# Second block of a two-block transformer kernel: activations kept by features, output weights stationary, outputs taken chunk by chunk, RMS factors behind the projections

**Trace summary.** The page is one execution under the profiler, slowest core; times in us unless marked ns, Lnnn a source line. Parts: engine busy times, 40 slices in busy tenths (PEclk is TensorE's granted clock), DMA queues, the critical chain, the costliest instruction groups (busy, mean ns, idle before and its releaser), DMA issues.

```text
span 3320.1 us, 45976 instructions
## 1 busy us (share of the span) xinstructions
PE 3137.9 (95%) x18020; PEld 2698.3 (81%) x18020; DVE 1988.0 (60%) x1814; ACT 972.5 (29%) x985; POOL 635.6 (19%) x628
## 2 busy tenths in 40 slices
PE   7999989999989999899998899899889999999899
PEld 3888879978868888688877698798878979888797
DVE  6654366657277433774338766675686656567644
ACT  1212122212122121211214343333533333343342
POOL 0210100114111010110101022122561202237020
PEclk9999999999999999899999999999989999999999
DMA  7533334322344333353333477586446859754464
GB/s 272 177 127 89 101 105 164 113 89 77 102 135 157 114 89 122 106 164 102 101 117 115 165 238 257 157 271 220 158 165 181 275 166 281 231 178 154 124 187 157
DMA packets 501035, 523.22 MB, mean 158 GB/s; under 512 B 15652, under 2 KB 432726, under 8 KB 500886
## 3 DMA queue, kind: packets, MB, share of 16 engines
q1 hardware_dynamic: 497720, 513.76, 48.2%
q0 software_dynamic: 3168, 7.36, 1.1%
HBM read 520.01 MB, written 1.05 MB: 157 GB/s over the span
## 4 chain that ended last, share of the span: by engine, by line
PE 80%; DVE 10%; ACT 3%; POOL 3%; issue 2%; DMA 2%; SPq 0%; DVEq 0%; ACTq 0%; POOLq 0%
PE ps L1730 43%; PE ps L1801 22%; PE ps L1770 7%; DVE wl L1034 2%; PE ps L1680 1%; ACT wh L708 1%; POOL wst L678 1%; PE ps L1716 1%; DVE x L1130 1%; PE ps L1833 1%; DMA wraw<-in_ffn_w_in 1%; POOL lnp L684 1%; ACT ptmp L739 1%; PE ps L1698 1%; DVE st L1157 1%
## 5 line engine op out<-in xcount | busy, mean ns | idle before, releaser
L1034 DVE TENSOR_TENSOR wl<-wraw,wh 128x2048 fp32r<-128x2048 f32 x341 | 852.6, 2501 | 685.2 <-ACT wh L708 678.2
L1730 PE MATMUL ps<-xh,wh 128*128 128x256 f32 (+1 forms) x3008 | 994.3, 331 | 23.1 <-DVE xl L1086 19.7
L1730 PE MATMUL ps<-xl,wh 128*128 128x256 f32 (+1 forms) x3008 | 989.3, 329 | 0.0
L1730 PE MATMUL ps<-xh,wl 128*128 128x256 f32 (+1 forms) x3008 | 989.2, 329 | 0.0
L708 ACT ACTIVATE wh<-wraw 128x2048 fp32r<-128x2048 f32 x341 | 652.3, 1913 | 617.2 <-PE ps L1801 574.6
L1730 PEld LDWEIGHTS ps<-xh,wh 128*128 128x128 f32 x3008 | 568.4, 189 | 84.7 <-issue 25.5
L1730 PEld LDWEIGHTS ps<-xl,wh 128*128 128x128 f32 x3008 | 568.0, 189 | 58.5
L1730 PEld LDWEIGHTS ps<-xh,wl 128*128 128x128 f32 x3008 | 568.3, 189 | 57.3
L1011 DVE SCALAR_TENSOR_TENSOR acc<-mraw,svec,acc 128x1024 f32<-128x1024 f32 x329 | 426.7, 1319 | 20.5 <-DMA mraw<-in_w_mod 7.9
L1801 PE MATMUL ps<-wh,hh 128*128 128x512 f32 x968 | 383.2, 396 | 1.7 <-DVE wl L1034 1.7
L1801 PE MATMUL ps<-wh,hl 128*128 128x512 f32 x968 | 382.9, 396 | 0.0
(11 more groups left out here) (338 smaller groups left out, 3057.4 us busy)
## 6 DMA issues: line engine op xcount, KB each, us to landing
wraw<-in_ffn_w_in SPq DMA_DIRECT2D x352, 512.0 KB, 5.1
wraw<-in_ffn_w_out SPq DMA_DIRECT2D x176, 512.0 KB, 4.2
mraw<-in_ada_w SPq DMA_DIRECT2D x72, 1024.0 KB, 7.6
mraw<-in_w_mod SPq DMA_DIRECT2D x64, 1024.0 KB, 5.4
wraw<-in_gmlp_w_in SPq DMA_DIRECT2D x48, 512.0 KB, 4.4
wraw<-in_mix_w_in SPq DMA_DIRECT2D x48, 512.0 KB, 4.7
wraw<-in_gmlp_w_out SPq DMA_DIRECT2D x24, 512.0 KB, 4.2
first_w<-in_w_mod SPq DMA_DIRECT2D x8, 1024.0 KB, 13.4
```

Of the source, the lines that this page charges most:

```text
L1034: dve.tensor_tensor(wl[:, slot], wraw[:, slot], wh[:, slot].bitcast(F32), ALU.subtract)\
L1730: m = pe.matmul(ps[:, bank, 0:width], a, b, start=k == p == 0, stop=k == KD - 1 and p == 2)
```

**Timings so far.**

| quantity | before |
|---|---|
| median time, 3 runs | 3317.07 us (3315.16 to 3328.78) |
| the profiled execution's own time | 3321.86 us |
| its span | 3320.1 us |
| TensorE busy | 3137.9 us, 95% |
| VectorE busy | 1988.0 us, 60% |
| ScalarE busy | 972.5 us, 29% |
| GpSimd busy | 635.6 us, 19% |
| mean granted TensorE clock | 0.971 of full speed |
| one section of modulation columns (L1680, 16 matmuls), in the chain of waits | 1.68 us |

**Computes.**

```python
def _modulate(x, shift, scale):   # x * (1 + scale) + shift
    ...
def second_block(x, c, ...):
    c_act = silu(c)
    for l in range(2):
        mod = c_act @ ada_w[l] + ada_b[l]            # nine sections of 1024
        sh1, sc1, gt1, sh2, sc2, gt2, sh3, sc3, gt3 = split(mod, 9)
        h = _modulate(_rmsnorm(x, ffn1_norm[l]), sh1, sc1)
        x = x + 0.5 * gt1 * _swiglu(h, ffn1_w_in[l], ffn1_w_out[l])   # 1024 -> 2*2816 -> 1024
        h = _modulate(_rmsnorm(x, mix_norm[l]), sh2, sc2)
        proj = h @ mix_w_in[l]                       # 1024 -> 3088
        mixed = concatenate([attention, conformer_conv, gla], -1) @ mix_w_out[l]
        x = x + gt2 * mixed
        h = _modulate(_rmsnorm(x, ffn2_norm[l]), sh3, sc3)
        x = x + 0.5 * gt3 * _swiglu(h, ffn2_w_in[l], ffn2_w_out[l])
    return x
```

**Change tried.** In the second block x lives in xT with features on the partitions. Weights are stationary in the output products too, so that the output has features on the partitions; the gate is then a column, applied with the residual in one operation for each chunk of 128 features. The input of an FFN is x times (1 + scale) times gain, without its RMS factor; the factor is made while the first units run, and VectorE applies it to both halves of each projection. The shift goes through the same weights as two extra columns of the moving operand (XW = 258). The mixer's input still has its factor ahead of the projection. The final output is transposed back in chunks.

```diff
+XW = T + 2
+FF_MODS = (2, 4, 6, 8, 10, 12, 14, 16, 18, 20, 22, 23)
+FF_COLUMNS = (9, 17)
+NATURAL, MIXED = tuple(range(8)), (0, 1, 4, 5, 6, 7, 2, 3)
...
+        xT = x[:, 0].rearrange("p t d -> p (t d)").rearrange("p (k q) -> p k q", k=KD)
...
         @block.gpsimd
             for s in subs:
+                nxt = after(s)
                 if s["block"] == 2:
-                    if s["kind"] == "mix":
-                        mix_tables(s)
...
+                    if s["kind"] == "ffn":
+                        for n in range(5, 8):
+                            j = order_in(s)[n]
+                            pool.wait_ge(xt_ready, 8 * s["m"] + n + 1)
+                            pool.tensor_tensor(sq[:, j], xT[:, j], xT[:, j], ALU.mult).then_inc(sq_pool, 1)
                     power()
...
+                    if nxt["kind"] == "mix":
+                        mix_tables(nxt)
+                if s["kind"] == "ffn" and s["block"] == 2:
+                    pool.wait_ge(w_used, s["n_unit"])
+                    split_h(KF, s["n_inq"], s["n_h"], T, 0)
...
         @block.scalar
+            def arrive(s):
...
+                for n, j in enumerate(order_in(s)):
+                    act.wait_ge(xt_ready, 8 * s["m"] + n + 1)
+                    act.activation(xh2[:, j, 0:T], xT[:, j], ACT.Copy, scale=pre[:, j:j + 1]).then_inc(hi_ready, 1)
+                    if n < 5:
+                        act.activation(sq[:, j], xT[:, j], ACT.Square).then_inc(sq_act, 1)
...
+                if s["kind"] == "ffn" and s["block"] == 2:
+                    u0, q0 = s["n_unit"], s["n_inq"]
+                    for i in range(33):
+                        if u0 + i + 1 < u_end:
+                            split_next(u0 + i)
+                        if i == 0:
+                            act.wait_ge(rb_ps, s["m"] + 1)
+                            act.activation(rstd_b, ps[:, 6, 0:T], ACT.Copy).then_inc(rb_ready, 1)
+                        if i < KF:
+                            pair = i % 2
+                            act.wait_ge(a_ready, s["n_sg"] - subs[B2]["n_sg"] + i + 1)
+                            act.wait_ge(pair_free, q0 + i)
+                            act.activation(sg[:, pair, T:2 * T], sg[:, pair, 0:T], ACT.Silu, bias=shift_col[:, pair, 0:1])\
+                                .then_inc(sg_ready, 1)
...
         @block.vector
+            def take_chunk(s, n):
...
+                dve.scalar_tensor_tensor(out=xT[:, j], in0=y, scalar=modc[:, s["i"] % 2, 2, 0, j:j + 1], in1=xT[:, j],
+                                         op0=ALU.mult, op1=ALU.add).then_inc(xt_ready, 1)
...
+            def arrive(s, nxt):
+
+                take_chunk(s, 0)
+                take_chunk(s, 1)
...
+                split_next(nxt["n_unit"] - 1)
+                if nxt["kind"] == "ffn":
+                    for n in range(8):
+                        if n + 2 < 8:
+                            take_chunk(s, n + 2)
+                        low_chunk(nxt, n)
+                    return
+                for n in range(2, 8):
+                    take_chunk(s, n)
+                mean_square(nxt)
+                dve.wait_ge(rb_ps, nxt["m"] + 1)
+                for n in range(9):
+                    if n < 8:
+                        j = NATURAL[n]
+                        dve.scalar_tensor_tensor(out=sq[:, j], in0=xT[:, j], scalar=prea[:, 0, j:j + 1], in1=ps[:, 6, 0:T],
+                                                 op0=ALU.mult, op1=ALU.mult).then_inc(t_ready, 1)
+                    if n:
+                        low_chunk(nxt, n - 1)
...
+                    def evac(i):
+                        pair = i % 2
+                        dve.wait_ge(w_used, u0 + i + 1)
+                        m = steps.mark(dve.tensor_copy(shift_col[:, pair], ps[:, 2 * pair:2 * pair + 2, T]))
+                        dve.tensor_tensor(sg[:, pair, 0:T], ps[:, 2 * pair, 0:T], rstd_b, ALU.mult).then_inc(a_ready, 1)
+                        m = steps.mark(dve.tensor_tensor(ht[:, pair, T:2 * T], ps[:, 2 * pair + 1, 0:T], rstd_b, ALU.mult))
+                        dve.wait_ge(sg_ready, s["n_sg"] + i + 1)
+
+                        dve.wait_ge(h_ready, s["n_h"] + i)
+                        steps.wait(m)
+                        dve.scalar_tensor_tensor(out=ht[:, pair, 0:T], in0=ht[:, pair, T:2 * T], scalar=shift_col[:, pair, 1:2],
+                                                 in1=sg[:, pair, T:2 * T], op0=ALU.add, op1=ALU.mult).then_inc(pair_free, 1)
...
+                    squares_summed()
+                    for i in range(33):
+                        if i < 32:
+                            split_next(u0 + i)
+                        if i == 0:
+                            mean_square(s)
+                            dve.wait_ge(rb_ready, s["n_sqp"] // 3 + 1)
...
+                            for sec, q in ff_mods(i):
+                                mod_unit(nxt, sec, q)
+                        if i < KF:
+                            evac(i)
...
         @block.tensor
+                    for i in range(KF):
+                        slot, pair = (u0 + i) % 2, i % 2
+                        pe.wait_ge(wlo_done, u0 + i + 2)
+                        pe.wait_ge(pair_free, q0 + i)
+                        for r in range(2):
+                            for n, k in enumerate(order):
+                                if i == r == 0:
+                                    pe.wait_ge(lo_ready, 8 * s["m"] + n + 1)
+                                at = slice(k * CW + r * P, k * CW + (r + 1) * P)
+                                for p, (a, b) in enumerate(parts(wh[:, slot, at], wl[:, slot, at], xh2[:, k], xl2[:, k])):
+                                    m = pe.matmul(ps[:, 2 * pair + r, 0:XW], a, b, start=n == p == 0, stop=n == KD - 1 and p == 2)
+                            if i == 1 and r == 0:
+                                rows_of_factors(s)
+                        m.then_inc(w_used, 1)
+                        if i == 0:
+                            squares_over_features()
+                        if nxt and i in FF_COLUMNS:
+                            columns(nxt, FF_COLUMNS.index(i))
+                    for i in range(KF // 2):
...
+                        for n, j in enumerate((4, 5, 6, 7, 0, 1, 2, 3) if i == 0 else s["order"]):
...
+                            for kk in range(2):
+                                w = slice(kk * D + j * P, kk * D + (j + 1) * P)
+                                h = slice((2 * i + kk) * T, (2 * i + kk + 1) * T)
+                                for p, (a, b) in enumerate(parts(wh[:, slot, w], wl[:, slot, w], hh[:, h], hl[:, h])):
+                                    m = pe.matmul(ps[:, j, 0:T], a, b, start=i == kk == p == 0, stop=i == KF // 2 - 1 and kk == 1 and p == 2,
+                                                  skip_group_check=i == 3)
+                            if i == 3 and n == 0 and nxt:
+                                columns(nxt, 2, 0, 384, False)
+                            if i == KF // 2 - 1 and n < 7:
+                                m.then_inc(y_tile, 1)
...
+            for n in range(8):
+                pe.wait_ge(xt_ready, 8 * (subs[-1]["m"] + 1) + n + 1)
+                for t in range(TT):
+                    m = pe.transpose(ps[:, n, t * P:(t + 1) * P], xT[:, n, t * P:(t + 1) * P], ident[:])
+                m.then_inc(fin_tr, 1)
```

More of the change, by code:

```diff
@@ L73, in plan @@
         n["pre"] += ns
-        n["tr"] += ns
-        if s["kind"] == "ffn":
+        if s["block"] == 2:
+            s["m"] = i - B2
+            s["order"] = MIXED if s["kind"] == "mix" else NATURAL
+            n["hi"] += 8 if s["kind"] == "mix" else 9
+            n["sqa"] += 8 if s["kind"] == "mix" else 5
+            n["sqp"] += 0 if s["kind"] == "mix" else 3
+        if i <= B2:
+            n["tr"] += ns
+        if s["kind"] == "ffn" and s["block"] == 2:
+            n["unit"] += 33
+            n["inq"] += KF
+            n["h"] += KF
+            n["sg"] += KF
+            n["tile"] += 7
+        elif s["kind"] == "ffn":
             s["groups"] = GROUPS[ns]
@@ L492, in _ @@
                     w_out = w_out.rearrange("(m p) n -> p m n", p=P)
+                if s["kind"] == "ffn" and s["block"] == 2:
+                    for idx in range(33):
+                        u = unit[0] + idx
+                        if idx < KF:
+                            load(u, u, [w_in[:, :, t, idx:idx + 1, :].rearrange("p k m c -> p k (m c)") for t in range(2)], True)
+                        else:
+                            load(u, u, [w_out[:, 2 * (idx - KF) + kk:2 * (idx - KF) + kk + 1, :] for kk in range(2)])
+                        for sec, q in ff_mods(idx) if nxt else ():
+                            load_mod(nxt, sec, q, sec * 4 + (12 * nxt["i"] + q + 1))
+                    unit[0] += 33
+                elif s["kind"] == "ffn":
                     m0 = 0
@@ L636, in _ @@
                                 .then_inc(col_full, 16)
```

(140 more changed lines are left out.)

177 lines of the change are left out of this document (119 added, 58 removed).

**After the run.** The kernel now needs 0.73% more time.

The changed kernel takes 3346.8 us in the median (3338.73 to 3347.76, 5 runs) against 3317.07 us before (3315.16 to 3328.78, 5 runs). The ratio over all these runs is 1.0073, 95% interval 1.005 to 1.0095: slower by some 24 us (the two medians alone differ by 29.7). Its profiled execution has a span of 3346.0 us, 25.9 more than before, at a mean granted TensorE clock of 0.965 (0.971 before).

A forecast was written before the change was run, and what follows sets the result against it. The prediction took TensorE to set the second block's time wherever weights and activations are ready, with boundaries empty of useful matmuls. It summed 53 - 12 - 36 = 5 us saved, giving 3312 us, range 3278 to 3345.

The forecast's parts named there:

- the gate as a third set of columns: Five sub-layers of the second block: a third set of modulation columns adds 1.7 us each, 8 us.
- The boundaries: Between second-block sub-layers: 16.4 us without useful matmuls shrinks to 7 into an FFN, 6 into a mixer, saving 9 or 10.
- the entry and the tail: Entry and tail of the second block: 6 us saved, by estimate.
- The loop through SiLU: FFN inputs: multiply, SiLU and splits take 13.0 us per two units against TensorE's 11.3; 36 us lost in three FFNs.
- GpSimd's mixer tables: Now ahead of splitting the hidden values on GpSimd, they might hold up the first units; part of the slower case.
- a slower end: Loop not absorbed and mixer tables hold up first units: 51 + 8 + 12 against 45 saved, about 3343 us; slower 0.26.
- The two extra columns of the moving operand: FFN input products: two extra columns in 4224 input matmuls add 4 us.
- The debits that the prediction named: Second block: 12 us for modulation columns (8) and extra moving columns (4), and 36 us for the SiLU loop.

**Why the prediction was wrong.**

The prediction forecast 3312 us, 5 saved, with a range of 3278 to 3345. The kernel took 3346.8, outside it and on the other side.

**Main cause, and the step that failed: the gate as a third set of columns.** The prediction counted it as matmuls of 1.7 us in each of five sub-layers, 8 us in all, and never asked when its result is read. In three FFNs the copy of these columns out of PSUM (0.16 us) stands in VectorE's queue behind the low split of the next weights (VectorE's writing of their low part), which can't begin before TensorE's current unit has ended, and TensorE's next unit waits for the copy. That is 4.55 us of idle TensorE in each, after which 25, 26 and 14 matmuls run at a granted clock of 0.50 (1.2 GHz) and lose about 2.3, 2.6 and 1.5 us more. With this copy put ahead of the split, and nothing else changed, the three output phases fell from 71.4, 71.5 and 70.5 to 64.2 us each, and the kernel took 3317.9 us, 0.9999 of the time before (interval 0.9988 to 1.0011), where the changed kernel on the same chip had 1.0061 (1.0041 to 1.0081). So the term of 8 us was really about 29: 9.2, 9.3 and 7.3 us of growth in the three output phases (0.5 us taken off each, by which the last FFN's, without these columns, grew too) and 1.7 us of columns in each of the two mixers.

**The boundaries: about right.** The forecast was 53 us saved at five boundaries, the entry and the tail, with slow first units already counted. The boundaries shrank from 79.3 to 15.0 us, the entry by 12.1 and the tail by 1.2, which is 77.7. The first two input units of an FFN, paced by VectorE's chunks and the late RMS factors, give back 7.1 us each in three FFNs (18.4 us where two units took 11.3) and 8.8 in the first, where the first unit also ran at a granted clock of 0.50 for a part. That leaves 48, or 44 with the mixers' slower first units (below).

**The loop through SiLU: right in kind, too large.** With the change SiLU waits for a multiply on VectorE, and ScalarE's high split of the next weights stands behind SiLU. The forecast was a period of 13.0 us for two units where TensorE needs 11.3, and after the columns' share 12 us lost in each of three FFNs, 36 in all. The trace shows 12.69 us against 11.53. The inputs of such an FFN take 145.8 us and those of the last FFN, which has no sums, 133.7; in the kernel before the two differ by about 4 already, for the columns. That leaves 8 us, 24 for three FFNs. With ScalarE's high split put ahead of SiLU, so that the link is gone, the kernel took 3324.0 us, 1.0007 of the time before (0.9993 to 1.0022), and the inputs of the four FFNs fell by 15 us against the changed kernel. The rest did not come back: in the second FFN ScalarE's split then waited 28.2 us for the weights' DMA, and GpSimd's cast, now at work beside VectorE, took 2195 ns instead of 397; how much each of these holds back was not measured. The prediction named this loop together with GpSimd's mixer tables as the way to a slower end. The loop by itself was not enough, and the tables hardly show: in the inputs of the two FFNs that make them, neither TensorE nor VectorE waits for GpSimd's splitting.

**The two extra columns of the moving operand: too small.** The forecast was 4 us over four FFNs. Units without waits take 5.76 us instead of 5.60, which is 13 us over some 80 units. Leaving the two columns out brings 5.72 and so accounts for about a quarter of it. What makes the other three quarters is open.

**The mixers: left out of the sum.** They grew by 10.9 us. Of these 3.4 are the gate's columns. Another 3.9 are the first unit (7.5 and 8.3 us instead of 5.9): behind the boundary its first 16 and 24 matmuls run at a granted clock of 0.50, 0.21 us apart. The trace of the kernel before has 64 more matmuls in that boundary, whose result nothing reads and which the change left out there, and the unit starts at 1.00; putting them back was not tried. And 2.5 are two waits behind that unit, of 1.65 and 0.84 us, for an operation of VectorE (L1761) for which the kernel before doesn't wait there. The last 1.1 us are less than the mixers differ between runs of the edited kernels (351.4 to 358.5 us for both).

The debits that the prediction named (12 + 36 us) are about what they came to together: 24 for the loop, 13 for slower input units, 9 for columns. The net moved to the other side by the wait that it didn't see, about 21 us. With the two moves together, the copy and the high split, the kernel took 3306.7 us, 0.9956 of the time before (0.9938 to 0.9974): the order of two queues cost the changed kernel about 35 us. How much the change itself then gains is less sure, as 10.8 of the 14.2 us between the profiled spans lie in the first block, which is not rewritten, and 3.4 in the second.

**What to carry to other kernels.**

A small operation whose result the busiest engine waits for must not stand behind a long one that itself waits for that engine: follow each new result to the queue that delivers it, and look at what stands ahead. When a product moves from one engine to two, look at what stands behind it in each queue, as the loop through all of them may become longer than the work of any. And an idle stretch is to be priced with the slow matmuls behind it.

**What the runs showed of the hardware.**

- Behind an idle stretch of 4.55 us TensorE's granted clock, 1.00 before it, was 0.50 for the next 5.6 us; 26 matmuls came 0.21 us apart instead of 0.12. Behind two more such stretches it was 25 and 14 matmuls, in the first and the third FFN.
- A shorter boundary cost clock: behind 16.4 us with broadcasts, transposes and 64 matmuls for nothing on TensorE the mixer's first unit started at a granted clock of 1.00; behind 7.5 us with 32 matmuls of one column and four small ones it had 0.50 for its first 16 matmuls and took 7.5 us instead of 5.9.
- Moving one ScalarE instruction made a GpSimd cast five times as long (397 to 2195 ns) and VectorE's sums 19% longer (1280 to 1523 ns). A cast now lies over a low split of VectorE (2569.27 to 2571.55, the split 2569.01 to 2571.29); in the changed kernel a cast of 0.40 us from 2160.96 ends ahead of the split at 2162.10.
- Input units of 48 matmuls took 5.72 us with 256 columns in the changed layout, whose rows are 258 apart, and 5.60 in the old one; the cause is open.
